# Padded rows for x in DRAM, and a later place for output weights, x reloads and the finished tile's sums

**Trace summary.** One profiled execution on the slowest core, in us unless ns is written; L12 is line 12 of the kernel. 1 busy time (PEld: TensorE's weight loads), 2 busy tenths in 40 slices (PEclk: granted clock), 3 DMA queues, 4 the chain that ended last, 5 costly groups with the idle time before them and its releaser, 6 DMA issues.

```text
span 1968.4 us, 38202 instructions; the slowest of 8 cores (1941.1 to 1968.4 us)
## 1 busy us (share of the span) xinstructions
PE 1835.8 (93%) x13523; PEld 925.4 (47%) x13693; DVE 886.0 (45%) x1398; ACT 824.5 (42%) x1400; POOL 569.4 (29%) x510
## 2 busy tenths in 40 slices
PE   3899999999899989989999999998989999999996
PEld 1454445455444545434545544544544454544453
DVE  2332643633462554363363274265337236337336
ACT  4223643512554342453342366334246334246433
POOL 4133531015432105443103453011535200435100
PEclk9787899999999999989999999999999999999998
DMA  9688454479872427722214542132872111551202
GB/s 226 117 179 161 149 107 99 79 162 185 194 199 49 134 62 221 229 86 65 70 33 106 156 159 62 37 111 51 234 252 73 57 49 42 132 154 50 59 27 118
DMA packets 197240, 233.08 MB, mean 118 GB/s; under 512 B 131808, under 2 KB 142176, under 8 KB 193728
## 3 DMA queue, kind: packets, MB, share of 16 engines
q0 software_dynamic: 39888, 116.56, 23.9%
q1 hardware_dynamic: 142448, 106.66, 20.1%
q10 hardware_dynamic: 14720, 7.40, 1.5%
HBM read 179.90 MB, written 63.08 MB: 123 GB/s over the span
## 4 chain that ended last, share of the span: by engine, by line
PE 77%; DVE 8%; DMA 6%; issue 4%; ACT 3%; SPq 1%; ACTq 1%; POOL 0%; DVEq 0%; another core or an unknown queue 0%; POOLq 0%
PE ps L439 21%; PE ps L530 18%; PE ps L606 17%; PE ps L548 10%; PE ps L461 4%; DVE slot L1005 4%; DMA vt<-phases 3%; PE ps L584 2%; DMA phases<-phases 1%; DVE x L1114 1%; DVE x L1005 1%; PE ps L419 1%; PE ps L479 1%; ACT sq L723 1%; DVE tmp L1089 1%
## 5 line engine op out<-in xcount | busy, mean ns | idle before, releaser
L439 PE MATMUL ps<-slot,wr 128*128 128x512 bf16 (+3 forms) x2242 | 487.0, 372 | 20.5 <-DVE slot L1005 12.0
L530 PE MATMUL ps<-slot,wr 128*128 128x512 bf16 (+4 forms) x2252 | 483.8, 364 | 19.2 <-ACT slot L768 14.3
L439 PEld LDWEIGHTS ps<-slot,wr 128*128 128x128 bf16 x2304 | 224.4, 100 | 256.4 <-issue 55.3
L1255 POOL TENSOR_TENSOR cw<-band,prm_sb 128x2560 bf16<-128x2560 f32 x48 | 226.0, 4713 | 375.7 <-DMA band<-band 141.9
L530 PEld LDWEIGHTS ps<-slot,wr 128*128 128x128 bf16 x2304 | 219.4, 99 | 212.9 <-issue 33.2
L768 ACT ACTIVATE slot<-ps 128x512 bf16<-128x512 f32 (+4 forms) x288 | 157.2, 551 | 274.3 <-PE ps L530 255.2
L1019 DVE SCALAR_TENSOR_TENSOR phases<-tmp,ps 128x512 bf16<-128x512 f32 (+2 forms) x144 | 91.4, 636 | 339.6 <-PE ps L439 276.2
L1114 DVE TENSOR_TENSOR x<-x,ps 128x512 f32<-128x512 f32 (+1 forms) x288 | 176.5, 624 | 147.8 <-PE ps L606 147.2
L606 PE MATMUL ps<-vreg,wr 128*128 128x512 bf16 (+3 forms) x1152 | 233.4, 362 | 9.5 <-DVE x L1114 5.7
L548 PE MATMUL ps<-wr,slot 128*128 128x512 bf16 (+1 forms) x1032 | 235.4, 379 | 6.6 <-DVE slot L1005 5.7
L1244 POOL DMA_DIRECT2D wr<-wbf x192 | 104.3, 544 | 464.6 <-PE ps L606 214.3
(11 more groups left out here) (70 smaller groups left out, 1243.3 us busy)
## 6 DMA issues: line engine op xcount, KB each, us to landing
wr<-wbf POOLq DMA_DIRECT2D x192, 256.0 KB, 3.4
wr<-w POOLq DMA_DIRECT2D x116, 256.0 KB, 7.7
wbf<-wr SPq DMA_DIRECT2D x96, 256.0 KB, 6.9
wr<-wps POOLq DMA_DIRECT2D x48, 256.0 KB, 4.1
vt<-phases SPq DMA_DIRECT2D x32, 352.0 KB, 4.5
vreg<-vt SPq DMA_DIRECT2D x32, 352.0 KB, 3.9
phases<-phases SPq DMA_DIRECT2D x208, 44.0 KB, 3.2
x<-x POOLq DMA_DIRECT2D x8, 1024.0 KB, 13.2
```

The lines of the kernel that those rows point to most:

```text
L439: mm = q.matmul(out=o[:, lo:N[c]], lhsT=wr[:, w, k * 128:k * 128 + 128], rhs=hn(g, c)[:, k, lo:], start=(k == 0), stop=(k == NQ - 1))
L530: mm = q.matmul(out=o[:, lo:N[c]], lhsT=wr[:, w, k * 128:k * 128 + 128], rhs=hn(g, c)[:, k, lo:], start=(k == 0), stop=(k == NQ - 1))
L1255: q.tensor_tensor(out=cw[w][:].rearrange("r g (c i) -> r g c i", i=P), in0=band[w][:].rearrange("r (g i) -> r g i", i=P).unsqueeze(2) .to_ ...
```

**Starting point.**

| what | value |
|---|---|
| median time, 3 runs | 1964.02 us |
| the profiled execution | 1969.97 us, span 1968.4 us (slowest core; cores 1941.1 to 1968.4) |
| TensorE busy (PE) | 1835.8 us, 93% |
| VectorE (DVE) / ScalarE (ACT) / GpSimd (POOL) busy | 886.0 / 824.5 / 569.4 us |
| chain of waits: share of PE / DVE / DMA / ACT | 77% / 8% / 6% / 3% |
| TensorE's first wait (first x and its squares) | 19.38 us |
| x loads to landing: at the start 1 MB / 768 KB | 14.4 / 29.5 us |
| out stores to landing, 1 MB, GpSimd's queue | 7.7 us |

**Reference program.**

```python
def conv_branch(h):                      # layers 0 and 2
    a, b, z = split(h @ w_in, 3)         # 1024 -> 3 x 1024
    u = a * sigmoid(b)
    u = causal_depthwise_conv(u, width=31) + dw_b
    u = layernorm(u, ln_g, ln_b)
    return (silu(u) * silu(z)) @ w_out
def pool_branch(h):                      # layers 1 and 3
    u, z = split(h @ w_in, 2)
    y = concat([(window_mean(u_g, w) - u_g) @ w_grp[g] for g, w in enumerate((2, 4, 8, 16))])
    return ((y + b_grp) * scale * silu(z)) @ w_out
def reference(x, ...):
    h = x
    for i in range(4):
        h = h + branch_i(rmsnorm(h, norm_g[i]))
    return rmsnorm(h, final_g)
```

**Modification.** In DRAM x and out get 16 unused floats behind each row of N[c] floats of a block, so a row of 512 tokens is 2048 contiguous bytes (384 tokens: 1536) instead of part of a run of 8192. The output weights and the x reloads on GpSimd's queue wait for the last v read back rather than for the last convolution. The final sums of the ending tile are moved one or more projections later on TensorE, ScalarE and VectorE. The first half of the first convolution moves from (2, 1) to (2, 2).

```diff
-XOFF = (0, 4096, 8192)
+PAD = 16
+ROW = tuple(n + PAD for n in N)
+XOFF = (0, 8 * ROW[0], 8 * (ROW[0] + ROW[1]))
+XLEN = 8 * sum(ROW)
...
-CONV_AB = {(2, 1): (0, 0), (2, 2): (0, 1)}
+CONV_AB = {(2, 2): (0, 1)}
...
+        def rows_of(d, t, c, k, n):
+
+            at = XOFF[c] + k * ROW[c]
+            return d[:, t, at:at + n * ROW[c]].rearrange("r (k n) -> r k n", k=n)[:, :, 0:N[c]]
...
@@ tensor_program, conv layer with L == 0 and t > 0
                                 if (c, e) == (0, 0):
+                                    strips(t - 1, 4, 1)
+                                if (c, e) == (0, 1):
                                     join(t - 1, 4, 1)
-                                if (c, e) == (0, 1):
+                                if (c, e) == (2, 0):
                                     strips(t - 1, 4, 2)
-                                if (c, e) == (1, 0):
+                                if (c, e) == (2, 1):
                                     join(t - 1, 4, 2)
...
                             if (e, c) in CONV_AB:
+                                if e == 2:
+                                    conv(g, 0, 0)
                                 conv(g, *CONV_AB[(e, c)])
...
-                            if (c, e) == (2, 2):
+                            if (c, e) == (2, 3):
                                 strips(t, 4, 0)
-                            if (c, e) == (2, 5):
+                            if (c, e) == (2, 7):
                                 join(t, 4, 0)
-                            if (c, e) == (2, 7):
-                                strips(t, 4, 1)
...
@@ scalar_program
-                    elif L == 0:
-                        high(t - 1, 4, 1)
...
                                 if (c, e) == (0, 0):
+                                    high(t - 1, 4, 1)
+                                if (c, e) == (0, 1):
                                     root(t - 1, 4, 1)
-                                    for k in range(NQ):
+                                    for k in range(4):
                                         square_x(t - 1, 4, 2, k)
-                                if (c, e) == (0, 1):
+                                if (c, e) == (1, 0):
+                                    for k in range(4, 8):
+                                        square_x(t - 1, 4, 2, k)
+                                if (c, e) == (2, 0):
                                     high(t - 1, 4, 2)
-                                if (c, e) == (1, 0):
+                                if (c, e) == (2, 1):
                                     root(t - 1, 4, 2)
...
@@ the last layer's squares: root(t, 4, 0) behind all squares of block 1
                         if c == 0 or not nxt:
                             high(t, 4, c)
+                        if not nxt:
                             root(t, 4, c)
+                    if nxt:
+                        root(t, 4, 0)
...
@@ vector_program
-                    elif L == 0:
-                        low(t - 1, 4, 1)
...
+                                if (c, e) == (0, 0):
+                                    low(t - 1, 4, 1)
+                                if (c, e) == (2, 0):
+                                    low(t - 1, 4, 2)
                                 if (c, e) == (0, 1):
-                                    low(t - 1, 4, 2)
                                     norm(t - 1, 4, 0, range(0, 4))
...
-                            if (c, e) == (2, 3):
+                            if (c, e) == (2, 5):
                                 low(t, 4, 0)
...
@@ gpsimd_program
-                    q.wait_ge(m_conv, 8 * n + 8)
+                    q.wait_ge(d_v[7], 16 * (n + 1))
                     if L == 0 and t:
                         reload_x(t, 0, 0)
                         reload_x(t, 0, 1)
...
@@ every load and store of x, as this one
-                h = 4 * N[c]
-                q.dma_start(out=xp[c][:, 4 * i:4 * i + 4, :].rearrange("r k n -> r (k n)"),
-                            in_=x_d[:, t, XOFF[c] + i * h:XOFF[c] + i * h + h]).then_inc(d_xp[c][i], 16)
+                q.dma_start(out=xp[c][:, 4 * i:4 * i + 4, :], in_=rows_of(x_d, t, c, 4 * i, 4)).then_inc(d_xp[c][i], 16)
```

More of the change, by code:

```diff
@@ L267, in build_program @@
     nc = bass.Bass("TRN2", target_bir_lowering=False, dynamic_dma_scratch_size=8192)
-    x_d = nc.dram_tensor("x", [128, NT, 8 * TT], F32, kind="ExternalInput").ap()
+    x_d = nc.dram_tensor("x", [128, NT, XLEN], F32, kind="ExternalInput").ap()
     w_d = nc.dram_tensor("w", [NW, 128, 1024], F32, kind="ExternalInput").ap()
@@ L273, in build_program @@
     scr_d = nc.dram_tensor("scr", [128, 2048], F32, kind="ExternalInput").ap()
-    out_d = nc.dram_tensor("out", [128, NT, 8 * TT], F32, kind="ExternalOutput").ap()
+    out_d = nc.dram_tensor("out", [128, NT, XLEN], F32, kind="ExternalOutput").ap()
     wps = nc.dram_tensor("wps", [2, 8, 128, 2, 512], BF16, kind="Internal").ap()
@@ L1272, in store_x @@
             def store_x(t, c, i):
-                lo, h = lo_hn(t, 4, c), 4 * N[c]
+                lo = lo_hn(t, 4, c)
                 q.wait_ge(v_nrm, norms_done(t, 4, c, 4 * i + 3))
-                o = out_d[:, t, XOFF[c] + i * h:XOFF[c] + i * h + h].rearrange("r (k n) -> r k n", k=4)
+                o = rows_of(out_d, t, c, 4 * i, 4)
                 q.dma_start(out=o[:, :, lo:], in_=x_sb[c][:, 4 * i:4 * i + 4, lo:]).then_inc(d_o[c][i], 16)
             def reload_x(t, c, i):
-                h = 4 * N[c]
                 q.wait_ge(d_o[c][i], 16 * t)
-                q.dma_start(out=x_sb[c][:, 4 * i:4 * i + 4, :].rearrange("r k n -> r (k n)"),
-                            in_=x_d[:, t, XOFF[c] + i * h:XOFF[c] + i * h + h]).then_inc(d_re[c][i], 16)
+                q.dma_start(out=x_sb[c][:, 4 * i:4 * i + 4, :], in_=rows_of(x_d, t, c, 4 * i, 4)).then_inc(d_re[c][i], 16)
             q.dma_start(out=PM[:, PM_RMS:PM_SEL], in_=pm_d[:, PM_RMS:PM_SEL]).then_inc(d_pm, 16)
@@ L1376, in load_x0 @@
             def load_x0(c, i):
-                h = 4 * N[c]
-                q.dma_start(out=x_sb[c][:, 4 * i:4 * i + 4, :].rearrange("r k n -> r (k n)"),
-                            in_=x_d[:, 0, XOFF[c] + i * h:XOFF[c] + i * h + h]).then_inc(d_x[c][i], 16)
+                q.dma_start(out=x_sb[c][:, 4 * i:4 * i + 4, :], in_=rows_of(x_d, 0, c, 4 * i, 4)).then_inc(d_x[c][i], 16)
             def load_ahead(t, c, i):
-                h = 4 * N[c]
-                q.dma_start(out=xp[c][:, 4 * i:4 * i + 4, :].rearrange("r k n -> r (k n)"),
-                            in_=x_d[:, t, XOFF[c] + i * h:XOFF[c] + i * h + h]).then_inc(d_xp[c][i], 16)
+                q.dma_start(out=xp[c][:, 4 * i:4 * i + 4, :], in_=rows_of(x_d, t, c, 4 * i, 4)).then_inc(d_xp[c][i], 16)
             def load_band(n, e):
@@ L1436, in store_last @@
             def store_last(c, i):
-                h = 2 * N[c]
                 q.wait_ge(v_nrm, norms_done(NT - 1, 4, c, 2 * i + 1))
-                q.dma_start(out=out_d[:, NT - 1, XOFF[c] + i * h:XOFF[c] + i * h + h],
-                            in_=x_sb[c][:, 2 * i:2 * i + 2, :].rearrange("r k n -> r (k n)")).then_inc(d_ol[c][i], 16)
+                q.dma_start(out=rows_of(out_d, NT - 1, c, 2 * i, 2),
+                            in_=x_sb[c][:, 2 * i:2 * i + 2, :]).then_inc(d_ol[c][i], 16)
             load_x0(0, 0)
@@ L1568, in _prep_core_inputs @@
     x4 = xc.reshape(NT, TT, NQ, 128)
-    xl = np.zeros((128, NT, 8 * TT), np.float32)
+    xl = np.zeros((128, NT, XLEN), np.float32)
     for i in range(3):
         part = x4[:, 8 * S0[i]:8 * (S0[i] + LEN[i])].transpose(3, 0, 2, 1)
-        xl[:, :, XOFF[i]:XOFF[i] + 8 * N[i]] = part.reshape(128, NT, -1)
+        xl[:, :, XOFF[i]:XOFF[i] + 8 * ROW[i]].reshape(128, NT, 8, ROW[i])[..., 0:N[i]] = part.reshape(128, NT, 8, -1)
     prm = common["prm"].copy()
@@ L1663 @@
         for k in range(3):
-            part = oc[:, :, XOFF[k]:XOFF[k] + 8 * N[k]].reshape(128, NT, NQ, N[k])
+            part = oc[:, :, XOFF[k]:XOFF[k] + 8 * ROW[k]].reshape(128, NT, NQ, ROW[k])[..., 0:N[k]]
             full[:, 8 * S0[k]:8 * (S0[k] + LEN[k])] = part.transpose(1, 3, 2, 0)
```

**Forecast.** TensorE was taken to bound the kernel, at 93% of the span; 11.2 + 2.6 + 1.6 + 10 - 2 - 1 = 22.4 us saved on its path took 1964 to 1942 us, range 1930 to 1958.

**Outcome.** Change in run time: -1.6%.

The changed kernel takes 1934.72 us (median of 4 runs, 1932.99 to 1936.18) against 1963.99 us; the ratio is 0.984, 95% interval 0.9803 to 0.9878. So it is faster by 29 us, or 1.6% (by the interval 1.2 to 2.0%). Times here are medians of all runs, while ratios and their intervals leave out the runs in which the cores of one die were slower at a lower granted clock.

A forecast was written before the change was run, and what follows sets the result against it.

The forecast's parts named there:

- The wait in the gate projection: Gate projection's four waits for ScalarE, 14.3 us: a late last v, delayed by x reloads and output weights; 10 us counted.
- The moved sums: At the two tile handoffs: squares' waits of 11.2 us vanish, joins save 2.6, first convolution 0.8 per handoff.
- Later loads: Reloads and output weights start some 15 us later, with about 30 us until use; 2 us charged.
- Packets of 2048 bytes: Small transfers get in between, but x may lose its share against the weights at the start; 1 us net charged.
- The strongest way to the other side: Crowded late reload, additions 10 us late in both tiles, first x 10 us later, ScalarE wait not the DMA's: 1979 us.

**Why the prediction held, and which of its terms were off.**

The kernel before stands at 1964 us; 1942 us were forecast (1930 to 1958) and 1934.7 measured. The main cause of the gain is that the last v (the last eighth of the convolution's result, which goes through DRAM and must be back before the out projection) no longer shares the DMA engines with 7.9 MB of loads. With only the output weights and x reloads moved behind it the kernel took 1943.66 us, ratio 0.9881 (0.9835 to 0.9927), about 23 us (14 to 32). With only the finished tile's sums moved it took 1959.05 us, ratio 0.9945 (0.9921 to 0.9968), about 11 us. The padding of x costs some 5 us at the start. That 23 and 11 less 5 give the 29 us measured doesn't show that the parts simply add: in the stages at the change from one tile to the next the moved sums gave 6.0 us alone and 12.1 us on top of the later loads (below), and the changed kernel without the padding had ratio 0.9795 (0.9754 to 0.9837), some 40 us on its chip.

**The wait in the gate projection is a late v, worth 10 of its 14.3 us.** The mechanism is right and shown: the chain of waits before has the v's write to DRAM for 23.11 us, then VectorE, ScalarE, TensorE; after, that write lands in 3.1 us (core 5) and the wait is 0.6 us. The write took long because its 1024 packets of 352 bytes went one for one with the longer packets of the loads: 970 packets of v's queue went through beside 987 of the loads' in 14 us, the former 0.34 MB and the latter 4.67 MB. With 5.8 of the 7.9 MB moved behind the last v the gain was the same (ratio 0.9894 with the output weights left ahead, 0.9893 with two of the six x reloads left ahead) and the write took 8.3 and 10.7 us. The term was mis-sized. The stages from a handoff (the change from one tile to the next) to the out projection shortened by 8.7 and 7.6 us with that change alone, 16.3 us, although TensorE's waits there were only 5.9 to 7.2 us each: behind such a wait TensorE had a granted clock of 0.50, and 16 matmuls took 5.28 us instead of 2.76 (cores 2 and 5). The prediction summed idle time, discounted it, and left out what the idleness does to the matmuls behind it. The whole kernel gained more than these two stages, 23 us against 16; where the rest lies isn't shown.

**The moved sums save 11.2 us of waits for squares, 2.6 at the joins and 1.6 at the first convolution, 15.4 in all.** The 11.2 us did vanish. But the joins' waits hardly shrank: on core 0 they were 2.53 and 2.56 us and became 1.92 and 2.28, the last join got a new wait of 1.21 and 1.74, and a wait of 2.0 and 2.1 us for a PSUM bank replaced the convolution's 0.8. Idle time at both handoffs on core 0 fell from 17.5 to 11.2 us only, so the step of the prediction that failed here is that the waits behind the moved sums stay as they are. The clock gives a part back. Before, the 16 matmuls behind each wait for squares took 6.11 and 6.20 us at the first handoff on core 5 where 3.62 is usual (4.76 and 5.31 on core 0); after, 3.61 and 3.63 behind the same sums on core 5 (though 8 matmuls behind the new bank wait took 2.44 instead of 1.46). Put on top of the later loads (x packed in both kernels), the moved sums shortened the four stages before and behind the two handoffs by 12.1 us (4.1 + 1.4 + 4.7 + 1.9). Without the later loads they gave 6.0 us in the same stages (4.6 - 2.6 + 4.5 - 0.5), because TensorE only came earlier to the same late v, for which the gate projection's wait grew from 14.2 to 25.6 us on core 5.

**Later loads cost 2 us.** They cost nothing that shows. The prediction let the reloads start 15 us later; with nothing against it the last v landed so soon that they were issued at 794.8 us instead of 794.4 on core 5, some 5 us later seen from the handoff, and the out projection's first wait for an addition stayed 0.77 us.

**Packets of 2048 bytes cost 1 us net.** They cost 5.4 us at the start, and their hoped-for use, that the last v gets through, isn't there: with the padding alone the v's write took 18.0 us instead of 21.2 and the gate projection's wait stayed (12.4 us against 14.2). At the start ScalarE waits for the parameters before the first squares, and these stand in SyncE's queue behind 2 MB of x. ScalarE's longest wait at the start of the changed kernel, on core 5:

```profile
ACT L734 <- DMA prm_sb<-prm: 19.2, 1, 19.2
```

and of the kernel before:

```profile
ACT L723 <- DMA prm_sb<-prm: 13.6, 1, 13.6
```

The DMA packets show why. On SyncE's queue (q1) those of x became 2048 bytes instead of 8192, while GpSimd's queue (q0) moved the first weights and constants. The lines give packets, MB and the share of the engines' time. From 10 to 28 us on core 5, before:

```profile
q1 hardware_dynamic: 757, 2.94, 54.0%
q0 software_dynamic: 749, 1.44, 49.4%
```

and after:

```profile
q0 software_dynamic: 1030, 1.99, 65.4%
q1 hardware_dynamic: 1031, 1.67, 38.6%
```

Both times the two queues went one for one, so with shorter packets SyncE's moved 1.67 MB instead of 2.94 and the weights got the rest. This is what the prediction feared, that x may lose its share against the weights, at 5.4 us and not 1. The issue itself stalled too. SyncE's queue at the start, the parameters and the four x loads of blocks 1 and 2, before:

```profile
1.99 0.42 SPq L1444 DMA_DIRECT2D prm_sb<-prm  x1
...
3.65 2.18 SPq L1378 DMA_DIRECT2D x<-x  x4
```

and after:

```profile
2.11 0.49 SPq L1455 DMA_DIRECT2D prm_sb<-prm  x1
...
3.77 16.72 SPq L1393 DMA_DIRECT2D x<-x  x4
```

The parameters were issued ahead of the stall, at nearly the same time, so the stall isn't what delayed them. With the changed kernel packed again the first strips were back at 19.9 us and the kernel took 1927.43 us; how much of that is more than the start's 5 us isn't resolved.

The Trainium skill, page "DMA: Bandwidth & Descriptors", section "Queues, rings and completion order", says that a DMA engine goes round-robin between queue rows, a packet at a time. The trace agrees in the counts above: 970 beside 987 at the last v, 757 beside 749 and 1031 beside 1030 at the start. With only 2.1 MB of weights ahead of the last v it was 1039 beside 297, which the trace doesn't explain. At the last v the padding changed little, as the reloads on GpSimd's queue went in packets of about 4 KB (7.87 MB in 2112 packets instead of 1504), and the weights kept theirs.

**The strongest way to the other side (1979 us)** had three parts. It had the additions late by 10 us behind a crowded reload: the reloads landed in 12.6 us and no addition was late. It had the first x 10 us later: the start lost 5. It had the gate projection's wait not be the DMA's: it was. The first and last are refuted, the second was half right. The 7 us between 1942 and 1934.7 are thus: 16 instead of 10 for the last v, 2 not paid for the later loads, 12 instead of 15.4 for the sums, 5 instead of 1 paid for the packets, net 0.6 us, and the remaining 6 or so lie in tile 0 (6.2 us by the medians of the cores). That part differs as much among kernels that do the same there, so it may be chance. So the total came out close partly by luck: the four terms were each off by 2 to 6 us, and the errors nearly cancel.

**What to carry to other kernels.**

Ask of every bulk load what small transfer on the critical path is under way at that moment; a load that isn't used for 30 us goes behind it, and here it was enough to move three quarters of the bytes. Count packets as well as bytes: beside the full load each short packet of the small transfer paid for one long packet of the other queue. Whether longer packets for v would have helped as much was not tried. Price a stall of the matmul engine by the length of its stage and not by the idle time alone: the matmuls behind a stall of 3 to 7 us mostly ran at half clock for a while, and 16 of them took up to 2.6 us more. And a change that takes a stall away upstream is worth its full price only when the next late thing downstream is gone too.

**What the runs showed of the hardware.**

- Two queues of different engines are no protection. v's 352 KB on SyncE's queue took 21.2 us to DRAM (20.2 to 24.1 on the eight cores) while 7.9 MB went on GpSimd's, 6 to 11 us beside 2.1 MB, and 3.1 us alone.
- With 7.9 MB of loads issued, the packets of the two queues went one for one although their lengths differ: 970 packets with 0.34 MB beside 987 with 4.67 MB in 14 us. With only 2.1 MB of weights issued it was 1039 beside 297, and why is open.
- Moving x in packets a quarter as long made the issuing queue itself stall at the start: 16.72 us for four loads instead of 2.18. The same rows of 2048 bytes went in packets of about 4 KB on GpSimd's queue.
- After waits of 3 us between matmuls TensorE's next 16 matmuls took up to 6.2 us instead of 3.6; after the wait of 1.9 us at the first join they took 3.61 us on one core and, without the padding, 5.30 on the same core. That short waits cost this sometimes, and what decides it, is open.
